# Recurrence values computed feature by feature, then turned into token rows on TensorE

**Profiler page.** The page is one execution under the profiler, slowest core; times in us unless marked ns, Lnnn a source line. Parts: engine busy times, 40 slices in busy tenths (PEclk is TensorE's granted clock), DMA queues, the critical chain, the costliest instruction groups (busy, mean ns, idle before and its releaser), DMA issues.

```text
span 1755.9 us, 32153 instructions
## 1 busy us (share of the span) xinstructions
PE 1696.6 (97%) x12653; PEld 1507.2 (86%) x12653; DVE 1091.8 (62%) x1748; ACT 744.7 (42%) x1111; POOL 298.1 (17%) x286
## 2 busy tenths in 40 slices
PE   5999999999999999899999999999999999999998
PEld 4776766788888888799999999999999899989986
DVE  6756577677664578855868663343753766654633
ACT  4367574465332342632323544346233643322323
POOL 2112196311000002532005221110102000000002
PEclk8999999999999999999999999999999999999999
DMA  9354532433333232263435752332543233332332
GB/s 311 110 145 106 157 109 74 143 89 104 96 96 108 84 98 73 80 180 119 131 104 159 218 138 86 97 109 81 167 120 97 65 92 96 89 102 84 96 94 75
DMA packets 321167, 201.17 MB, mean 115 GB/s; under 512 B 51280, under 2 KB 303815, under 8 KB 320919
## 3 DMA queue, kind: packets, MB, share of 16 engines
q1 hardware_dynamic: 300976, 160.79, 32.2%
q0 software_dynamic: 7952, 24.83, 4.7%
q10 hardware_dynamic: 12118, 13.88, 2.3%
HBM read 177.75 MB, written 17.24 MB: 111 GB/s over the span
## 4 chain that ended last, share of the span: by engine, by line
PE 82%; DVE 7%; ACT 4%; issue 2%; SPq 2%; DMA 1%; POOL 1%; ACTq 0%; DVEq 0%; POOLq 0%
PE ps L1467 68%; SPq L854 2%; DVE wlo L2151 1%; PE ps L1768 1%; PE ps L1667 1%; PE ps L1778 1%; PE ps L1794 1%; PE ps L1608 1%; PE ps L1998 1%; PE ps L1682 1%; DVE acol L2226 1%; PE ps L2094 1%; PE ps L1584 1%; ACT whi L912 1%; PE ps L2090 1%
## 5 line engine op out<-in xcount | busy, mean ns | idle before, releaser
L1467 PE MATMUL ps<-zhi,whi 128*128 128x258 f32 (+2 forms) x2072 | 638.5, 308 | 3.4 <-DVE wlo L2151 1.4
L1467 PE MATMUL ps<-zlo,whi 128*128 128x258 f32 (+2 forms) x2072 | 633.5, 306 | 0.0
L1467 PE MATMUL ps<-zhi,wlo 128*128 128x258 f32 (+2 forms) x2072 | 632.1, 305 | 0.0
L1467 PEld LDWEIGHTS ps<-zhi,whi 128*128 128x128 f32 x2072 | 390.9, 189 | 28.1 <-issue 3.0
L2151 DVE TENSOR_TENSOR wlo<-stage,whi 128x1024 fp32r<-128x1024 f32 x256 | 322.5, 1261 | 139.0 <-ACT whi L912 127.1
L1467 PEld LDWEIGHTS ps<-zlo,whi 128*128 128x128 f32 x2072 | 390.2, 188 | 19.3 <-issue 1.0
L1467 PEld LDWEIGHTS ps<-zhi,wlo 128*128 128x128 f32 x2072 | 390.9, 189 | 18.2
L912 ACT ACTIVATE whi<-stage 128x1024 fp32r<-128x1024 f32 x256 | 269.3, 1054 | 315.8 <-PE ps L1467 260.2
L1467 PE MATMUL ps<-ghi,whi 128*128 128x512 f32 x340 | 134.7, 396 | 0.0
L1467 PE MATMUL ps<-glo,whi 128*128 128x512 f32 x340 | 134.2, 395 | 0.0
L1467 PE MATMUL ps<-ghi,wlo 128*128 128x512 f32 x340 | 134.0, 394 | 0.0
(11 more groups left out here) (426 smaller groups left out, 2854.4 us busy)
## 6 DMA issues: line engine op xcount, KB each, us to landing
stage<-in_w_up_dram SPq DMA_DIRECT2D x88, 512.0 KB, 3.8
stage<-in_w_in_dram SPq DMA_DIRECT2D x74, 512.0 KB, 4.0
stage<-in_w_down_dram SPq DMA_DIRECT2D x32, 512.0 KB, 3.9
ring<-in_w_ada_dram POOLq DMA_DIRECT2D x24, 512.0 KB, 4.6
adab<-in_w_ada_dram SPq DMA_DIRECT2D x16, 512.0 KB, 8.2
stage<-in_w_down_dram SPq DMA_DIRECT2D x16, 384.0 KB, 3.4
stage<-in_w_o_dram SPq DMA_DIRECT2D x8, 512.0 KB, 4.0
ring<-in_w_ada_dram SPq DMA_DIRECT2D x8, 512.0 KB, 3.8
```

The lines of the kernel that those rows point to most:

```text
L1467: last = pe.matmul(out, w(a, k), x(k, t0, t1), start=(k == 0 and a is whi and x is x_hi), stop=(k == ks - 1 and a is wlo))
```

**Starting point.**

| what | value |
|---|---|
| median of 3 runs | 1760.17 us (1756.51 to 1763.28) |
| the profiled execution, its own time | 1757.67 us |
| its span | 1755.9 us |
| TensorE busy, share of the span | 1696.6 us, 97% |
| VectorE / ScalarE / GpSimd busy | 1091.8 / 744.7 / 298.1 us |
| mean granted TensorE clock | 0.994 of full speed |
| first ten value jobs, then the first `outputs` | 887.5 to 917.6 us |
| last ten value jobs, then the first head's scores | 987 to 1015.3 us |
| value matmuls, 128x256, line 1998 | 480, 281 ns each from start to end |
| TensorE's waits within 870 to 1030 us | 1.1 us for a value eviction, 1.0 us for a transfer |
| load of a unit of `w_in`, issue to landing | 4.0 us |
| ScalarE's eviction of 128x528 to `spill` | 0.61 us |

**Task.**

```python
def hgrn2_mixer(q, f_logit, i_in, og, lb, norm_g):
    ...
    f = lbf + (1.0 - lbf) * jax.nn.sigmoid(f_logit.astype(jnp.float32))
    log_f = jnp.log(f)
    ...
    vh = heads(i_in.astype(jnp.float32))
    cum = jnp.cumsum(heads(log_f), axis=3)
    q_in = qh * jnp.exp(cum)
    k_in = kh * jnp.exp(-cum)
    ...
    def chunk_step(state, xs):
        qi, ki, ko, v, dec = xs
        scores = jnp.where(causal, jnp.einsum('bhtd,bhsd->bhts', qi, ki), 0.0)
        o = jnp.einsum('bhts,bhsv->bhtv', scores, v) + jnp.einsum('bhtd,bhdv->bhtv', qi, state)
        state = dec[..., None] * state + jnp.einsum('bhsd,bhsv->bhdv', ko, v)
        return state, o
```

**Patch.** The 20 value jobs become 8 jobs of the usual form (`ia` with 4, `ib` with 4), 128 features by 528 tokens, 48 matmuls of 264 columns each. ScalarE evicts each into a column tile `vcol`; TensorE turns it by five 128x128 transposes into the banks of the job that it came from, between the two halves of the next job; ScalarE copies the turned rows to `Vt` and then releases the pair. The order of the scan steps, the skip step and the kernel shift is moved with it, and so is that of the gates' logs and exponentials. The core of the diff:

```diff
@@ -185,11 +185,9 @@
     p.gemm("u", 8)
     p.gemm("q", 8)
     p.gemm("f", 8)
-    p.shared("i0", 2, TB2)
-    p.shared("i1", 2, TB2)
+    p.gemm("ia", 4)
     p.gemm("ga", 8)
-    p.shared("i2", 2, TB2)
-    p.shared("i3", 2, TB2)
+    p.gemm("ib", 4)
     p.gemm("og", 8)
     p.gemm("gb", 8)
     p.gemm("glu", 8)
...
@@ -202,6 +200,8 @@
 
 
 CH = [8, 8, 6]
+GATE_LOGS = [(0, 1, 2, 3), (4, 5, 6, 7), (), ()]
+GATE_EXPS = [(), (), (0, 1, 2), (3, 4)]
 SPILLED = ["q", "f", "ga", "og", "gb"]
 FFN_ORDER = [("up", 0, 16), ("up", 1, 16), ("down", 0, 8), ("up", 2, 12), ("down", 1, 8), ("down", 2, 8)]
...
+        vcol = [at("vcol0", [P, T2], ZUO + 2 * row), at("vcol1", [P, T2], RSO)] + spill
...
+        def value_no(m):
+
+            return (J["ia"] + m) if m < 4 else (J["ib"] + m - 4)
+
+        def value_cols(m):
+
+            return vcol[m % 2 + 2 * (m // 4)]
 
         def spill_no(name, j):
...
             loads("q", 6, 8)
             loads("f", 0, 8)
-            loads("i0", 0, 2)
+            loads("ia", 0, 2)
             shifted(0)
-            loads("i1", 0, 2)
+            loads("ia", 2, 4)
+            shifted(1)
             loads("ga", 0, 2)
-            shifted(1)
             loads("ga", 2, 4)
             y_store(0)
             loads("ga", 4, 6)
             for b in range(2, NB5):
                 shifted(b)
                 y_store(b - 1)
-                name, j = (("ga", b + 4) if b < 4 else ("i2", b - 4) if b < 6 else ("i3", b - 6))
+                name, j = ("ga", b + 4) if b < 4 else ("ib", b - 4)
...
-            def value_job(c, j):
-
-                n = J["i%d" % c] + j
+            def value_out(m):
+
+                n = value_no(m)
                 act.wait_ge(marks, plan.full[n])
-                act.activation(Vt[:, j, c * 256:(c + 1) * 256], ps[:, 2 * (n % 2), 0:256], ACT.Copy)\
-                   .then_inc(emptied[n % 2], 1)
+                if m % 4 >= 2:
+                    act.wait_ge(vt_mm, m - 1)
+                if m in (4, 5):
+                    wait_spilled(act, "ga", m + 2)
+                act.activation(wide(value_cols(m)[:, :], T2), acc(n, T2), ACT.Copy).then_inc(vcol_done, 1)
+
+            def value_rows(m):
+
+                s = 2 * (value_no(m) % 2)
+                act.wait_ge(vt_mm, m + 1)
+                act.activation(Vt[:, 0:4, m * P:(m + 1) * P], ps[:, s, :].rearrange("p (b d) -> p b d", b=4), ACT.Copy)
+                act.activation(Vt[:, 4, m * P:(m + 1) * P], ps[:, s + 1, 0:P], ACT.Copy)\
+                   .then_inc(emptied[value_no(m) % 2], 1)
 
             def k_evac(b):
                 act.wait_ge(k_mm, b + 1)
...
@@ -1302,19 +1320,21 @@
                     k_evac(0)
                 elif j == 6:
                     k_shift(0)
-            for c in range(2):
-                for j in range(TB2):
-                    ahead("i%d" % c, j)
-                    if (c, j) == (0, 0):
-                        k_evac(1)
-                    elif (c, j) == (0, 3):
-                        k_shift(1)
-                    value_job(c, j)
+            for m in range(4):
+                ahead("ia", m)
+                if m == 0:
+                    k_evac(1)
+                    k_shift(1)
+                else:
+                    value_rows(m - 1)
+                value_out(m)
             for b in range(NB5):
                 act.wait_ge(y_mm, b + 1)
                 act.activation(Y5[:, 8 * b:8 * b + 8, :].rearrange("p (q r) c -> p r q c", r=2),
                                ps[:, 4:6, 0:4 * NC5].rearrange("p r (q c) -> p r q c", c=NC5), ACT.Copy).then_inc(y_done, 1)
                 ahead("ga", b)
+                if b == 0:
+                    value_rows(3)
                 spilled("ga", b, ACT.Sigmoid)
                 if b + 2 < NB5:
...
@@ -1333,19 +1353,19 @@
                 act.wait_ge(ep_done, h + 1)
                 act.activation(LF[:, h, :], LF[:, h, :], ACT.Exp, scale=-1.0).then_inc(em_done, 1)
 
-            act.wait_ge(lb_done, 1)
-            for j in range(TB2):
-                ahead("i2", j)
-                if j < 4:
-                    gate_log(2 * j)
-                    gate_log(2 * j + 1)
-                value_job(2, j)
-            for j in range(TB2):
-                ahead("i3", j)
-                gate_exps(j)
-                value_job(3, j)
-            for h in range(TB2, HEADS):
+            act.wait_ge(lb_step, 3)
+            for m in range(4, 8):
+                ahead("ib", m - 4)
+                if m > 4:
+                    value_rows(m - 1)
+                for h in GATE_LOGS[m - 4]:
+                    gate_log(h)
+                for h in GATE_EXPS[m - 4]:
+                    gate_exps(h)
+                value_out(m)
+            for h in range(5, HEADS):
                 gate_exps(h)
+            value_rows(7)
 
             def gate_ahead(m):
 
...
 
-            def products(n, T, ks, w, x_hi, x_lo, fresh=None):
+            def products(n, T, ks, w, x_hi, x_lo, fresh=None, between=None):
 
                 last = None
                 for b, t0, t1 in halves(T):
+                    if b and between:
+                        between()
                     out = ps[:, 2 * (n % 2) + b, 0:t1 - t0]
                     for k in range(ks):
                         if fresh and b == 0:
...
                     wait_emptied(pe, n, i)
-                products(n, T, ks, lambda a, k: a[u % NHL][:, k * P:(k + 1) * P], x_hi, x_lo, fresh)\
+                products(n, T, ks, lambda a, k: a[u % NHL][:, k * P:(k + 1) * P], x_hi, x_lo, fresh, between)\
                     .then_inc(marks, 1)
 
             def zx(part):
...
-            def value_jobs(c):
-
-                name = "i%d" % c
-                for j in range(TB2):
-                    n = J[name] + j
-                    wait_emptied(pe, n)
-                    out = ps[:, 2 * (n % 2), 0:256]
-                    for k in range(KD):
-                        uu, o = (U[name] + k // 4) % NHL, (k % 4) * 256
-                        if j == 0 and k % 4 == 0:
-                            pe.wait_ge(split_done, U[name] + k // 4 + 1)
-                        for a, x in ((whi, zhi), (wlo, zhi), (whi, zlo)):
-                            mm = pe.matmul(out, x[:, k, TS2[j]:TS2[j] + P], a[uu][:, o:o + 256],
-                                           start=(k == 0 and a is whi and x is zhi), stop=(k == KD - 1 and x is zlo))
-                    mm.then_inc(marks, 1)
+            def value_turn(m):
+
+                pe.wait_ge(vcol_done, m + 1)
+                n = value_no(m)
+                for b, t0 in enumerate(TS2):
+                    mm = pe.transpose(ps[:, 2 * (n % 2) + b // 4, (b % 4) * P:(b % 4) * P + P], value_cols(m)[:, t0:t0 + P],
+                                      const("ident"))
+                mm.then_inc(vt_mm, 1)
+
+            def value_job(m):
+
+                gemm("ia" if m < 4 else "ib", m % 4, zx(zhi), zx(zlo), T2,
+                     between=(lambda: value_turn(m - 1)) if m % 4 else None)
 
             for j in range(8):
                 gemm("f", j, zx(zhi), zx(zlo), T2)
                 if j == 3:
                     kernels(0)
             kernels(1)
-            value_jobs(0)
-            value_jobs(1)
+            for m in range(4):
+                value_job(m)
             for b in range(NB5):
                 outputs(b)
+                if b == 0:
+                    value_turn(3)
                 gemm("ga", b, zx(zhi), zx(zlo), T3)
                 if b + 2 < NB5:
                     kernels(b + 2)
-            value_jobs(2)
-            value_jobs(3)
+            for m in range(4, 8):
+                value_job(m)
 
             def head_scores(h):
 
...
@@ -2065,8 +2087,8 @@
                 if h:
                     pe.wait_ge(st_done, NB64 * h)
                 else:
-                    wait_job_out(pe, J["i3"] + TB2 - 2)
-                    wait_job_out(pe, J["i3"] + TB2 - 1)
+                    wait_job_out(pe, value_no(6))
+                    wait_job_out(pe, value_no(7))
                 for b in range(4):
                     for g in range(2):
                         r = slice(4 * CK * g, 4 * CK * g + 4 * CK)
@@ -2103,6 +2125,8 @@
             pe.wait_ge(rmask_done, 1)
             for h in range(HEADS):
                 head_scores(h)
+                if h == 0:
+                    value_turn(7)
                 gate_job(2 * h)
                 head_keys(h)
...
@@ -2779,12 +2803,14 @@
                     wc_real(1)
                 if j == 5:
                     skip(0)
-            for c in range(2):
-                for j in range(TB2):
-                    ahead("i%d" % c, j)
-                    scan(52 + 2 * (TB2 * c + j), 54 + 2 * (TB2 * c + j))
-                    if (c, j) == (0, 2):
-                        skip(1)
+            for m in range(4):
+                ahead("ia", m)
+                if m == 0:
+                    scan(52, 55)
+                    skip(1)
```

(42 more changed lines are left out.)

**Estimate beforehand.** The prediction took TensorE to bound both changed stretches, with waits eating most of its saving: 1760.2 us plus 1 for the first pass, minus 1 for the second, gave 1760 us, range 1753 to 1766.

**After the run.** Change in run time: +0.82%.

The kernel became slower: 1774.35 us (median of 4 runs, 1771.44 to 1775.0) against 1760.03 us before, ratio 1.0082 with a 95% interval of 1.0069 to 1.0096. That is 14.3 us more, outside the predicted range of 1753 to 1766 us.

What follows compares the result with a forecast made beforehand.

Steps and rivals of the forecast that it cites:

- The work of TensorE: Both passes: 480 value matmuls (57.9 us) become 384 (46.9 us), 40 added transposes cost 5.4 us; TensorE's own work falls 5.6 us.
- The first pass: First value jobs: gains about 3.5 us and loses up to 6 to waits; entered in the sum as plus 1 us.
- four transfers: First pass: ScalarE issues four shifted-kernel transfers (3.06 us) before evicting the first value job; TensorE waits 4 us.
- a late weight load: First pass: the first following weight unit loads behind four shifted transfers on the sync queue; perhaps 2 us more.
- The second pass: TensorE gains about 2 us, but VectorE's chain is not shortened; gains 0 to 2 us, entered as minus 1 us.
- The copy on VectorE that the prediction watched: Second pass: the first head's second scores wait for this copy, which ended at 1022.44, 0.26 us before they start.
- The slower branch: Late value evictions hold both banks, about 2 us in each of six jobs: 1770 us; slower by over 0.5% given 0.07.

**Why the prediction was wrong.**

It forecast no change, 1760 us with a range of 1753 to 1766, and the kernel took 14.3 us more (1774.35 against 1760.03 us).

**Main cause.** ScalarE works its instructions in order, and the change put the split of a weight unit ahead of the last value eviction. That unit's load is issued behind 48 small copies on the sync queue, which take 28 us, and lands at 1027 us. ScalarE waited 11.4 us for it, and the last value job, finished at 1021.0 us, stood behind that wait. VectorE, whose half of the split also stood ahead of its gate products, waited 10.4 us with it. After the landing ScalarE still had the rows of one job and the exponentials of two heads to do, some of which need those products, and began the last value eviction at 1031.96 us. TensorE had then waited since 1022 us, 10.4 us in all, and the stretch from the last `ga` job to the last `og` job grew by 14.1 us. Issued two groups of copies in, instead of six, the load took 12.7 us off (1761.67 us). With the load as late as ever, and only its split moved behind the evictions and the gate work, 14.4 us came off (1759.95 us). The split was moved on both engines together, and how much each of them counts for stays open.

**The work of TensorE: right.** The prediction let it fall by 5.6 us: 480 matmuls (57.9 us) become 384 (46.9 us), and 40 transposes cost 5.4 us. Measured without a wait ahead of them, a job takes 5.88 us and five transposes 0.55 us, so eight of each take 51.4 us, and the fall is 6.5 us. Each pass holds half of the jobs, so each saves about 3.3 us; the prediction gave 3.5 us to the first pass and 2 to the second.

**The first pass: right in mechanism, incomplete in price.** The prediction had the value eviction held back by four transfers that ScalarE issues ahead of it, and a 4 us wait of TensorE; it was 3.5 us. It added about 2 us for a late weight load. ScalarE did wait 4.0 us for that load, but TensorE never stood for it. What came in its place was the clock: behind the 3.5 us wait the granted clock was 0.50, and five transposes took 1.33 us instead of 0.55 and 48 matmuls 7.90 us instead of 5.88, which is 2.8 us. The wait and the clock, less the 3.3 us saved and less a wait of 1.1 us that only the kernel before had there, make 1.9 us; the pass came out 2.1 us longer, where the prediction had 1 us. With the transfers and loads put back in order there, the pass took 4.5 us less and the kernel 6.3 us less (1768.02 us).

**The second pass: here it failed.** The prediction said "So the second pass gains 0 to 2 us"; it lost 14.1 us. It counted VectorE's gate products and ScalarE's logs and exponentials, and did not ask when each weight split on ScalarE and VectorE became due under the new plan of jobs, nor when its load could land: the wait for a late load ahead of the last value eviction, 10.4 us on TensorE, stood in its sum as nothing. The trace of before showed that load waited for, with ScalarE idle for 3.15 us until 1023.9 us. The copy on VectorE that the prediction watched instead was late as well, but it ended 2.9 us before the second scores of the first head started (1038.8 and 1041.7 us). The low clock came on top, behind the wait of 10.4 us and behind one of 2.0 us before it. The parts, read from the trace: waits for value evictions 12.4 us, for turned rows 1.7 us; the half level of the clock in the second half of the last value job (4.3 us instead of 2.9), in five transposes (1.33 instead of 0.71) and in the first `og` job (7.4 instead of 5.9), 3.5 us; less the half of TensorE's saving, 3.3 us. That makes 14.3 us. It leaves out 1.8 us of TensorE's waits in the first heads that only the kernel before had, so the account is rough by about that much.

**The slower branch.** The prediction's way to slower, value evictions that hold the banks about 2 us in each of six jobs, was put at 1770 us (its own terms, 12 us of waits less 5.6 us of saved work, give 1766.6) and was not what happened. One wait of 10.4 us and two of 3.5 and 2.0 us did it, each from a different cause.

**What the smaller work was worth.** With the load issued early and the first pass put back in order the kernel took 1756.57 us, 2.6 us less than the kernel before beside it (1759.22 us), of the 6.5 us that TensorE's work shrank by. The profile shows most of the remainder as waits: in the second pass TensorE still waits 4.2 us for ScalarE's evictions and row copies, which stand behind logs, exponentials and a weight split. This was read from the trace, and no run took these waits away. Whether the late split together with the mended first pass would be faster yet was not tried.

**What to carry to other kernels.**

When the number of jobs that share a weight unit changes, write down anew when each unit's split is due on every in-order engine, and when its load can land; a split whose load may land late must stand behind everything that TensorE is about to wait for. Count small transfers in a queue by their issue time (48 took 28 us), since a weight load behind them is late by all of it. And price a wait on TensorE above its length: here 3.5 us of standing cost another 2.8 us at the half clock, and 10.4 us another 2.1.

**What the runs showed of the hardware.**

- A wait of 2.0 us on TensorE, in front of the same five transposes, was followed by a granted clock of 0.62 and 0.53 (means of 2 us each) in the kernel with the early load, and of 1.00 in the one with the late split and in the one with the early load and the first pass in order. After waits of 3.5 and 10.4 us it was 0.50. The transposes and the half job behind the 2.0 us wait took 5.1 us with the early load and 3.5 us with the late split. So the price of this short wait differed by 1.6 us between two profiles; this may be why the late split gained 1.7 us more than the early load, which was not isolated.
- In a row of 264-column matmuls, each with its own weight load, the next starts 0.12 us after the last (5.88 us for 48), and in a row of 256-column ones after 0.12 us too (14.47 us for 120). So the old form cost more by the number of its matmuls, 480 against 384, and not by the pace of each.
